# Expert weights gathered from the float32 input instead of from a bf16 copy in HBM

## The diff under test

The two bf16 tensors in HBM, the transfers that fill them and the wait for these are gone. The gathers of the expert stage read the float32 inputs with the same row indices and write the same bf16 buffers, so the cast happens in the transfer.

```diff
--- before.py
+++ after.py
@@ -111,8 +111,6 @@
     x1_d = nc.dram_tensor("x1s", [S, D], F32, kind="Internal").ap()
     ys_d = nc.dram_tensor("yss", [R, D], BF16, kind="Internal").ap()
     st_d = nc.dram_tensor("sts", [R, 2], I32, kind="Internal").ap()
-    wgub_d = nc.dram_tensor("wgub", [NE * 128, 8192], BF16, kind="Internal").ap()
-    wdnb_d = nc.dram_tensor("wdnb", [NE * 128, 4096], BF16, kind="Internal").ap()
     g2s_d = nc.dram_tensor("g2s", [128, 1024], F32, kind="Internal").ap()
 
     es = ExitStack()
@@ -1025,11 +1023,6 @@
         def layer_gpsimd(e):
             cleared.extend(sem.clear(e, setup_names))
 
-            def cast_weights(x):
-                rows = slice(x * 128, (x + 1) * 128)
-                e.dma_start(out=wgub_d[rows, :], in_=wgu_d[rows, :]).then_inc(sem("expert_weights_cast"), 16)
-                e.dma_start(out=wdnb_d[rows, :], in_=wdn_d[rows, :]).then_inc(sem("expert_weights_cast"), 16)
-
             def rstd_1(s):
                 e.wait_ge(sem("mean_square_1"), s + 1)
                 if s > 0:
@@ -1102,19 +1095,15 @@
                 if s > 0:
                     h2(r, 1)
                 vn(s, 1)
-                cast_weights(4 * s)
                 if s > 0:
                     h2(r, 2)
                     h2(r, 3)
                 vn(s, 2)
                 vn(s, 3)
-                cast_weights(4 * s + 1)
                 for t in range(8):
                     scale_probs(s, t)
                     if t == 1 and s + 1 < NST:
                         rstd_1(s + 1)
-                    if t == 4:
-                        cast_weights(4 * s + 2)
                 if s + 1 < NST:
                     e.wait_ge(sem("scores_summed"), 8 * s + 8)
                     e.tensor_copy(out=KT[:, 0:128], in_=KT[:, 512:640]).then_inc(sem("k_moved"), 1)
@@ -1122,7 +1111,6 @@
                     e.tensor_copy(out=VA[:, 0, :], in_=VA[:, 4, :]).then_inc(sem("v_moved"), 1)
                 for cc in range(8):
                     mt(s, cc)
-                cast_weights(4 * s + 3)
                 rstd_2(s, 0)
                 rstd_2(s, 1)
 
@@ -1405,7 +1393,6 @@
         def expert_gpsimd(e):
             last_tok = e.to_reg(S - 1)
             last_w = e.to_reg(NE * 128 - 1)
-            e.wait_ge(sem("expert_weights_cast"), 16 * 2 * NE)
             for i in range(NSTEP):
                 j, lane = block_of(i), i % NLANE
                 if i >= NXG:
@@ -1416,13 +1403,13 @@
                 if i >= NLANE:
                     e.wait_ge(sem("gate_up_summed"), i - NLANE + 1)
                 e.indirect_dma_start(out=WGU[lane][:, :, :, :].rearrange("p g c f -> p (g c f)"), out_offset=None,
-                                     in_=wgub_d[:, :],
+                                     in_=wgu_d[:, :],
                                      in_offset=bass.IndirectOffsetOnAxis(ap=IDXW[:, j:j + 1], axis=0),
                                      bounds_check=last_w, oob_is_err=False).then_inc(sem("gate_up_landed%d" % lane), 16)
                 if i >= NLANE:
                     e.wait_ge(sem("down_summed"), 2 * (i - NLANE + 1))
                 e.indirect_dma_start(out=WD[lane][:, :, :].rearrange("p a b -> p (a b)"), out_offset=None,
-                                     in_=wdnb_d[:, :],
+                                     in_=wdn_d[:, :],
                                      in_offset=bass.IndirectOffsetOnAxis(ap=IDXW[:, j:j + 1], axis=0),
                                      bounds_check=last_w, oob_is_err=False).then_inc(sem("down_landed%d" % lane), 16)
 
```

## What the kernel has to compute

```python
def hierarchical_moe(h, ...):                 # T = 4096 tokens a core, D = 1024
    # top-1 of 4 groups, top-2 of its 8 experts: 8192 (token, expert) rows
    # sorted by expert, each expert's rows padded to blocks of 128
    def expert_block(args):
        xb, e = args                          # (128, 1024), expert number
        return (jax.nn.silu(xb @ w_gate[e]) * (xb @ w_up[e])) @ w_down[e]
    yr = lax.map(expert_block, (xr, block_e)).reshape(R, D)
    out = jax.ops.segment_sum(yr * row_w[:, None], row_tok, num_segments=T)

# reference(): h = adaLN(rms_norm(x)); one input projection to q, k, v, gMLP and gates
# windowed attention and gMLP branch, merged, w_o, residual
# h = adaLN(rms_norm(x)); x = x + g2 * hierarchical_moe(h, ...); rms_norm(x)
```

## Baseline

| what | value |
|---|---|
| time, median of 3 runs | 2449.51 us (2441.95 to 2461.4) |
| the profiled execution's own time | 2465.63 us |
| its span, slowest core (core 2) | 2464.1 us (others from 2395.4) |
| PE busy | 1625.1 us, 66% |
| DVE busy | 1144.2 us, 46% |
| GpSimd (POOL) busy | 950.9 us, 39% |
| ACT busy | 574.1 us, 23% |
| software DMA queue (q0) | 278.69 MB, 55.2% of 16 engines' span |
| hardware DMA queue (q1) | 127.02 MB, 16.4% |
| HBM read, written | 649.88 MB, 168.46 MB |

### One profiled run, no edit

How to read it: one execution, slowest core, us unless ns; L and a number is a source line. 1 busy time by engine, 2 the same in 40 slices (tenths; PEclk the granted TensorE clock), 3 DMA queues, 4 the chain that set the end, 5 groups by cost and what they waited for, 6 DMA issues and landing times. The chain is left out here.

```text
span 2464.1 us, 31004 instructions; the slowest of 8 cores (2395.4 to 2464.1 us)
## 1 busy us (share of the span) xinstructions
PE 1625.1 (66%) x9079; PEld 835.1 (34%) x9247; DVE 1144.2 (46%) x2117; ACT 574.1 (23%) x1239; POOL 950.9 (39%) x884
## 2 busy tenths in 40 slices
PE   0307786796877968869679770037899888889200
PEld 0104343352443534425335340013444444444100
DVE  6783543645536445355364555002333333333578
ACT  0003412315123242141321410001222222222222
POOL 1202332342424424325134232733444444443476
PEclk9658887888889889878898975569999999999655
DMA  9986895496593965957769540089557789976698
GB/s 186 176 159 112 129 136 104 106 146 151 104 144 86 148 134 114 133 122 120 120 113 140 125 103 2 1 252 328 164 160 265 247 225 281 282 260 195 199 331 315
DMA packets 98680, 407.72 MB, mean 165 GB/s; under 512 B 30483, under 2 KB 31187, under 8 KB 85716
## 3 DMA queue, kind: packets, MB, share of 16 engines
q0 software_dynamic: 53648, 278.69, 55.2%
q1 hardware_dynamic: 44868, 127.02, 16.4%
HBM read 649.88 MB, written 168.46 MB: 332 GB/s over the span
## 5 line engine op out<-in xcount | busy, mean ns | idle before, releaser
L446 PE MATMUL bank<-ht,win 128*128 128x512 bf16 x1545 | 419.5, 422 | 25.2 <-DVE ut L718 18.3
L1449 PE MATMUL bank<-wgu,xtt 128*128 128x512 bf16 x736 | 282.8, 384 | 84.6 <-ACT xtt L1529 48.9
L1451 PE MATMUL bank<-wgu,xtt 128*128 128x512 bf16 x768 | 295.1, 384 | 8.5 <-DMA wgu<-wgub,idxw 6.9
L1081 POOL TENSOR_TENSOR pn<-sx,small 128x1024 bf16<-128x1024 f32 (+1 forms) x64 | 119.3, 1864 | 435.7 <-DVE small L786 367.1
L446 PEld LDWEIGHTS bank<-ht,win 128*128 128x128 bf16 x1600 | 161.7, 107 | 231.3 <-issue 105.0
L1496 DVE TENSOR_TENSOR act<-sg,bank 128x512 bf16<-128x512 f32 x96 | 66.0, 688 | 315.4 <-ACT sg L1522 248.8
L1424 POOL DMA_INDIRECT wd<-wdnb,idxw x96 | 94.8, 988 | 295.8 <-PE bank L1473 277.3
L1473 PE MATMUL bank<-wd,actt 128*128 128x512 bf16 x736 | 174.5, 379 | 2.9 <-DVE actt L1505 1.3
L1522 ACT ACTIVATE sg<-bank 128x512 f32<-128x512 f32 x96 | 57.3, 597 | 493.7 <-PE bank L1451 426.2
L964 ACT ACTIVATE sx<-sx,small 128x256 f32<-128x256 f32 (+1 forms) x256 | 125.9, 493 | 134.9 <-DVE small L774 134.8
L1449 PEld LDWEIGHTS bank<-wgu,xtt 128*128 128x128 bf16 x768 | 75.6, 98 | 202.9 <-issue 136.4
(11 more groups left out here) (212 smaller groups left out, 2847.4 us busy)
## 6 DMA issues: line engine op xcount, KB each, us to landing
wgub<-w_gu POOLq DMA_DIRECT2D x32, 2048.0 KB, 23.1
xr<-x SPq DMA_DIRECT2D x64, 512.0 KB, 7.4
wdnb<-w_dn POOLq DMA_DIRECT2D x32, 1024.0 KB, 30.4
yss<-yo SPq DMA_DIRECT2D x96, 256.0 KB
x1s<-xr SPq DMA_DIRECT2D x32, 512.0 KB, 20.1
x<-x1s SPq DMA_DIRECT2D x32, 512.0 KB
out<-y SPq DMA_DIRECT2D x32, 512.0 KB
wad<-w_ada POOLq DMA_DIRECT2D x24, 512.0 KB, 19.9
```

What stands on the lines that cost most here:

```text
L446: mm = e.matmul(out=bk[:, :], lhsT=WIN[:, kc, col:col + 128], rhs=HT[:, kc, :], start=(kc == 0), stop=(kc == 7))
L1081: e.tensor_tensor(out=PN[t % 2][:, :, lo:256], in0=SX[t % 2][:, :, lo:256], in1=bc(rec4.unsqueeze(2), [128, 4, 256 - lo]), op=ALU.mult).th ...
L1449: e.matmul(out=banks[gb_][:, :], lhsT=XTt[i % 2][:, c, :], rhs=WGU[lane][:, 0, c, :], start=(c == 0), stop=(c == 7))
L1451: mm = e.matmul(out=banks[ub_][:, :], lhsT=XTt[i % 2][:, c, :], rhs=WGU[lane][:, 1, c, :], start=(c == 0), stop=(c == 7))
```

## A guess before measuring

The prediction took the expert stage to become DMA bound, with TensorE waiting for weights. From 2450 us it added 270 for that stage and took off 35 for the layer stage: 2685 us, range 2595 to 2780.

## On the chip

The kernel now needs 8.8% more time.

The changed kernel takes 2669.35 us (median of 10 runs, 2664.29 to 2712.18), the kernel before 2460.23 us (2441.95 to 2518.44). The ratio is 1.088, 95% interval 1.0853 to 1.091: 8.8% slower.

A forecast was written before the change was run, and what follows sets the result against it.

The forecast's parts named there:

- main cause: Expert stage: fetching float32 weights turns it from TensorE bound to DMA bound, some 950 us against 680, so +270 us.
- what the layer stage gives back: Layer stage: losing 100 MB of copies saves at most 145 us, counted as 35 us, as PE, DVE and small chains pace it.
- The price of a load: Expert stage: a casting load of an expert takes 20 us against 9.8; 37 loads gain 10.2 us each, 377 us.
- DMA work against TensorE work: Expert stage: DMA work becomes about 905 us, more than TensorE's 680; some 950 us with gaps from the order of loads.
- ScalarE's waits for x as partly off the path: Layer stage: ScalarE waited 48.9 us in 900 for x, GpSimd 42.8 for stores of h2, both taken as partly off the path.
- The way to the other side: Expert stage stays at 680 us if casts are priced by bytes written; layer stage gives back 50 or more: 2400 us; faster 0.03.

## Looking back

### Why the prediction was right, and which term was mis-sized

The forecast was 2685 us in a range of 2595 to 2780, slower with a chance of 0.95; the kernel took 2669.35 us. It had the main cause and nearly its size, and undersized what the layer stage gives back. That the total came so close is in part luck: the expert stage grew by 287 us where 270 were forecast, the layer stage shrank by 83 where 35 were, and the two errors partly cancel.

**Main cause.** The expert stage became bound by its gathers because its casting gathers kept the software queue busy 1.8 times as long as the bf16 ones, about in step with the float32 bytes that they read. With the same 35328 packets and 138.49 MB written, the software queue was busy for 812 us instead of 454, and the stage took 967 us instead of 680. With the gathers changed to bf16 rows of the same number and size, and still no copies, the stage took 655 us and the whole kernel 2379.17 us, 0.965 of the time before where the changed kernel takes 1.088: by these ratios the float32 gathers cost about 300 us (0.123 x 2450), by the stage 312. With gathers that cast from float32 but read only as many bytes as bf16 ones, the stage took 660 us and the kernel 2359.08: the size of what is read decides, and not the cast as such. That run halved the elements together with the bytes, so a price for each element cast is not ruled out; that a MB read costs 3.2 to 3.5 us with and without a cast speaks against it.

**The price of a load.** The forecast took 20 us for a load of an expert's weights that casts, by what the copies had cost, against 9.8 us for a bf16 load: 377 us more in all. The traces have 36 loads and 358 us, 9.9 us each. That step held to 5%.

**DMA work against TensorE work.** The forecast set about 905 us of DMA work against TensorE's 680 and took the larger, plus gaps, as 950. Measured: a share of 0.92 over 967 us, 890 us of DMA work, and 77 us of gaps where 45 were allowed. TensorE waited 217.5 us for gate and up weights and 100.6 us for tokens, whose gathers stand in the same queue.

**The layer stage: the term that was mis-sized.** The forecast counted 35 us back from the copies that are gone, since the compute engines and small chains seemed to pace the stage and the waits for transfers to lie partly off the path. It was 83 us by the traces, and with the copies put back alone the kernel rose by 82 us, to 2751.4. With the copies' 64 issues kept and their bytes gone it was 2665.49, so the traffic was at fault and not GpSimd's issue time.

The step that failed is the reading of ScalarE's waits for x as partly off the path. These waits were 63.7 us (48.9 in the 900 us that the forecast looked at), 10.3 to 14.8 in each of five super-tiles, and these five were 59 us longer than after the change, 55 of it right there. ScalarE works in a fixed order and the exponentials of the softmax stand behind the squares of x, so VectorE's denominators, GpSimd's scaling and TensorE's next scores wait as well: TensorE stood 117.9 us ahead of the score matmuls, up to 15.3 at a time, and after the change 61.9, never over 3.2. Another 27 us stood behind a single stop of GpSimd, 29.3 us for a store of h2, in the second super-tile. GpSimd's other long waits for h2, 55.2 us ahead of the probabilities in the last two super-tiles, ended after the stretch that the forecast read, and moved these super-tiles by about 8 us only, as GpSimd would have stood there for VectorE. These shares are read by aligning the traces before and after; no run isolated one of the waits. What a wait costs was thus not to be read from its length, but from what stands behind it in its engine's order.

Why a store of 256 KB took 16.9 us to land (median, 2.0 without the copies) can be worked out from rows, though no run isolated it. From 300 to 1200 us before, the copies were 2901 packets of 24.6 KB (71.47 MB in all) and took 0.551 x 900 = 496 us of 16 engines, so each packet held its engine for 496 x 16 / 2901 = 2.7 us; a load or store of the layer stage is 144 packets (13824 packets for 96 transfers in the trace after), 9 per engine. If an engine takes one packet of each queue in turn, such a store needs by this estimate about 9 x 2.7 = 25 us while a copy runs: 27.6 us was the median for the stores of h2 in that stretch, 19.8 for those of x1, twice their size. The loads of x are issued right behind the four stores of h2 of a super-tile, and the first two of them in the third super-tile took 48 us. By the Trainium skill, page "DMA: Bandwidth & Descriptors", section "Queues, rings and completion order", each DMA engine goes round the queues packet by packet. The trace agrees in size: 2.0 us without big packets beside it, 16.9 with them.

**The way to the other side.** The strongest case for a faster kernel was a queue that prices a cast by bytes written, with loads near 10 us and 2400 us in all. Two runs show what that would have given: without the copies and with loads at the bf16 price the kernel took 2359 and 2379 us. With the same bytes written the float32 gathers kept the queue busy for 812 us instead of 454, and that way was closed.

### What to carry to other kernels

Price a gather that casts float32 to bf16 by its source bytes: here the cast saved room at the destination and no time on the way. A copy to the narrow type pays where it runs in a stage with DMA time to spare and the data is then read in one that has none; here it cost 82 us in one stage and saved about 290 in the next, although each expert was read only about once (36 loads for 32 experts). And a background transfer is not free because its own landing is not waited for: look at how late the loads and stores beside it land, and at what stands behind them in the order of the engine that waits. A ScalarE wait of 10 to 15 us for a load, just ahead of the exponentials, held four engines up.

### What had not been expected of the hardware

- In a burst, casting gathers read somewhat faster than plain ones did. In the first burst of the expert stage after the change (1535 to 1580 us) the software queue wrote 7.85 MB in 45 us, 174 GB/s, which is at most 349 GB/s read, at a queue share of 101%; before (1614 to 1640 us) it wrote 7.84 MB in 26 us, 302 GB/s read, at a share of 95%. Over the whole stage no such lead is left: casting gathers that read as much as bf16 ones kept the queue busy for 482 us, the plain ones for 474. The Trainium skill, page "HBM Reference", section "Specifications (TRN2)", gives some 358 GB/s as a core's share of its HBM when both cores of a pair stream; the 349 lies just below it. Whether that share or the core's own DMA engines set the rate was not tried.
- The "HBM read" line of a page counts gathers whose index is out of bounds. It rose by exactly 100.66 MB (649.88 to 750.54) although the copies' 201.3 MB of reads were gone, so the gathers' reads must have risen by 302 MB: 96 loads of 3.15 MB, while the queue moved 36. For such gathers read the queue's own bytes.
